# Recurrent projections of the token mixer taken in the order decay, gates, keys, receptance, values, one a level

**Trace summary.** The page is one execution under the profiler, slowest core; times in us unless marked ns, Lnnn a source line. Parts: engine busy times, 40 slices in busy tenths (PEclk is TensorE's granted clock), DMA queues, the critical chain, the costliest instruction groups (busy, mean ns, idle before and its releaser), DMA issues.

```text
span 1797.7 us, 22270 instructions
## 1 busy us (share of the span) xinstructions
PE 1724.2 (96%) x8756; PEld 1407.5 (78%) x8756; DVE 879.6 (49%) x1169; ACT 674.9 (38%) x1017; POOL 130.2 (7%) x126
## 2 busy tenths in 40 slices
PE   7999999999999899999999999969998899999997
PEld 6777778878778788888888778859986688888886
DVE  5633444633436565444335774665345654444333
ACT  5145664225554333332224543453122433333221
POOL 0001002001001000000004000001330200000000
PEclk9999999999999999999999999965999999999998
DMA  5312213322212132223333211200001222232331
GB/s 195 124 65 71 83 59 96 128 82 71 83 60 83 59 118 94 94 94 97 97 100 129 71 59 48 68 9 1 1 19 47 82 83 94 97 103 92 96 97 56
DMA packets 40744, 143.91 MB, mean 80 GB/s; under 512 B 4816, under 2 KB 4832, under 8 KB 40384
## 3 DMA queue, kind: packets, MB, share of 16 engines
q1 hardware_dynamic: 37008, 130.87, 22.5%
q0 software_dynamic: 2192, 8.73, 1.5%
q10 hardware_dynamic: 1440, 2.88, 0.4%
HBM read 140.37 MB, written 2.10 MB: 79 GB/s over the span
## 4 chain that ended last, share of the span: by engine, by line
PE 79%; DVE 14%; ACT 5%; issue 1%; DMA 0%; ACTq 0%; DVEq 0%
PE bank L449 22%; PE bank L450 21%; PE bank L451 21%; PE bank L431 9%; DVE sb_w_low L1113 3%; DVE sb_E L1113 2%; PE bank L437 2%; DVE sb_near L1500 1%; PE bank L667 1%; PE bank L646 1%; ACT sb_E L1829 1%; PE bank L603 1%; ACT sb_w_high L1829 1%; DVE sb_xg_low L1121 1%; DVE sb_x L1113 1%
## 5 line engine op out<-in xcount | busy, mean ns | idle before, releaser
L1113 DVE TENSOR_TENSOR sb_w_low<-sb_raw,sb_w_high 128x1024 fp32r<-128x1024 f32 (+1 forms) x253 | 311.2, 1230 | 389.7 <-ACT sb_w_high L1829 383.6
L449 PE MATMUL bank<-sb_xg_high,sb_w_high 128*128 128x512 f32 x1176 | 469.5, 399 | 24.7 <-DVE sb_xg_low L1121 15.0
L450 PE MATMUL bank<-sb_xg_low,sb_w_high 128*128 128x512 f32 x1176 | 461.9, 393 | 0.0
L451 PE MATMUL bank<-sb_xg_high,sb_w_low 128*128 128x512 f32 x1176 | 461.8, 393 | 0.0
L1829 ACT ACTIVATE sb_w_high<-sb_raw 128x1024 fp32r<-128x1024 f32 (+1 forms) x253 | 263.2, 1040 | 359.2 <-PE bank L451 328.9
L449 PEld LDWEIGHTS bank<-sb_xg_high,sb_w_high 128*128 128x128 f32 x1176 | 223.1, 190 | 92.2 <-issue 32.3
L451 PEld LDWEIGHTS bank<-sb_xg_high,sb_w_low 128*128 128x128 f32 x1176 | 223.1, 190 | 47.7
L450 PEld LDWEIGHTS bank<-sb_xg_low,sb_w_high 128*128 128x128 f32 x1176 | 223.4, 190 | 44.5
L451 PE MATMUL bank<-sb_h_high,sb_w_low 128*128 128x512 f32 x352 | 136.9, 389 | 0.0
L449 PE MATMUL bank<-sb_h_high,sb_w_high 128*128 128x512 f32 x352 | 136.9, 389 | 0.0
L450 PE MATMUL bank<-sb_h_low,sb_w_high 128*128 128x512 f32 x352 | 136.9, 389 | 0.0
(11 more groups left out here) (333 smaller groups left out, 2131.3 us busy)
## 6 DMA issues: line engine op xcount, KB each, us to landing
sb_raw<-w_ffn_in SPq DMA_DIRECT2D x88, 512.0 KB, 3.3
sb_raw<-w_ffn_out SPq DMA_DIRECT2D x32, 512.0 KB, 3.5
sb_raw<-w_tok SPq DMA_DIRECT2D x24, 512.0 KB, 3.4
sb_raw<-w_mix_f SPq DMA_DIRECT2D x18, 512.0 KB, 3.2
sb_raw<-w_rot SPq DMA_DIRECT2D x16, 512.0 KB, 3.6
sb_raw<-w_qk SPq DMA_DIRECT2D x16, 512.0 KB, 3.3
sb_raw<-w_out SPq DMA_DIRECT2D x16, 512.0 KB, 3.2
sb_raw<-w_ffn_out SPq DMA_DIRECT2D x16, 384.0 KB, 3.1
```

The lines of the kernel that those rows point to most:

```text
L449: e.matmul(out, w[0], v[0], start=first, stop=False)
L450: e.matmul(out, w[0], v[1], start=False, stop=False)
L451: return e.matmul(out, w[1], v[0], start=False, stop=last)
L1113: e.tensor_tensor(out, a, b, op).then_inc(*v.up(*signal))
```

**Starting point.**

| what | us |
| --- | --- |
| median of 3 runs | 1797.5 (1794.08 to 1800.74) |
| the profiled execution's own time | 1799.55 |
| its span | 1797.7 |
| PE busy in the span | 1724.2 (96%) |
| DVE busy | 879.6 (49%) |
| ACT busy | 674.9 (38%) |

**Computes.**

```python
prev = jnp.pad(p_rw, ((0, 0), (1, 0), (0, 0)))[:, :T]
p_rw = p_rw + (prev - p_rw) * rwkv_mu
rr, rk, rv, xw, xa, xg = jnp.split(
    p_rw, [G, 2 * G, 3 * G, 3 * G + RWKV_DECAY_LORA, 3 * G + RWKV_DECAY_LORA + RWKV_A_LORA], axis=-1)
w_log = -jax.nn.softplus(-(rwkv_w0 + jnp.tanh(xw) @ rwkv_w2)) - 0.5
decay = jnp.exp(-jnp.exp(w_log))
a = jax.nn.sigmoid(rwkv_a0 + xa @ rwkv_a2)
g_r = jax.nn.sigmoid(xg) @ rwkv_g2
kk = split_heads(rk * rwkv_k_k)
kk = kk / jnp.maximum(jnp.sqrt(jnp.sum(kk * kk, axis=-1, keepdims=True)), 1e-12)
rk = rk * (1.0 + (a - 1.0) * rwkv_k_a)
r_h, k_h, v_h = split_heads(rr), split_heads(rk), split_heads(rv)
o_r = rwkv7_scan(r_h, split_heads(decay), k_h, v_h, kk, split_heads(a))
```

**Patch.** The projections go in the order 6, 7, 2, 3, 0, 1, 4, 5 (decay and rate, gate, keys, receptance, values), one in each of the levels 0 to 7. What followed from level 6 on is put into levels 1 to 9. New homes for three arrays (`sigma`, `a_gate`, and `cum` in `square`) and for the key squares let this happen while the normalised input is still being read. Three of the exponentials are written over `cum` and `sigma` instead of `rE` and `tmp`. The number of the operations stays what it was.

```diff
+RWKV_ORDER = (6, 7, 2, 3, 0, 1, 4, 5)
...
-    values, projections = mixer_group(1), mixer_tiles(*range(2, 10))
+    values, projections = mixer_group(1), mixer_tiles(*(2 + f for f in RWKV_ORDER))
...
 # TensorE
         def fill_gla(n):
             if n < 2:
                 next(values_g)
+            if n < 8:
                 next(projections)
-            elif n < 6:
-                next(projections)
-                if n in (2, 4):
-                    next(projections)
-                if n == 5:
-                    p.mark("xg read", MIX_NORM)
-            else:
-                next(operand_prep)
+            if n == 2:
+                decay_and_gate_in()
+            if n == 4:
+                gate_out()
+                key_norm()
+            if n == 7:
+                p.mark("xg read", MIX_NORM)
+            if n == 8:
+                key_turned()
 
         linear_attention("gla", fill_gla)
-        for _ in operand_prep:
-            pass
+        bonus_sums()
...
 # VectorE
+        def decay_sums():
+            v.wait_ge(*of("sigma", 1))
+            for f in range(2):
+                scan(m.cum[:, f, :], m.sigma[:, f, :], "sigma summed", f)
+            tt(before, m.cum, m.sigma, ALU.subtract, "sigma before")
...
         def fill_gla(n):
             if n < 2:
                 next(values_g)
-                if n == 0:
-                    finish_hgrn()
+            if n == 0:
+                finish_hgrn()
+            if n == 4:
+                decay_sums()
+            if n == 5:
+                key_floor()
+            if n < 8:
                 next(projections)
-            elif n < 6:
-                next(projections)
-                if n in (2, 4):
-                    next(projections)
-            else:
-                next(operand_prep)
+            if n == 8:
+                keys()
+            if n == 9:
+                receptance()
...
 # ScalarE
+        def gates():
             for f in range(2):
                 for what, out, bias in (("sigma", m.sigma, "rwkv_w0"), ("a gate", m.a_gate, "rwkv_a0")):
                     a.wait_ge(*of(what + " in", f))
                     act(out[:, f, :], bank(what, f)[:, :], what, f, func=ACT.Sigmoid, bias=mem.col(bias, f))
+            a.wait_ge(*of("rwkv mixed", 7))
             act(m.mixed[:, 7, :], m.mixed[:, 7, :], "rwkv sigmoid", func=ACT.Sigmoid)
...
+        def decay_exps():
             a.wait_ge(*of("sigma before"))
             act(m.eB, m.cum, *STEP, func=ACT.Exp, scale=-HALF_E)
-            act(m.rE, m.cum, *STEP, func=ACT.Exp, scale=HALF_E)
-            act(m.tmp, m.tmp, "rwkv exps", func=ACT.Exp, scale=-HALF_E)
...
+            act(m.cum, m.cum, *STEP, func=ACT.Exp, scale=HALF_E)
+            act(m.sigma, m.sigma, "rwkv exps", func=ACT.Exp, scale=-HALF_E)
...
         def fill_gla(n):
             if n < 2:
                 next(values_g)
-                if n == 0:
-                    finish_hgrn()
+            if n == 0:
+                finish_hgrn()
+            if n == 1:
+                decay_in()
+            if n == 2:
+                bend_gate("gla")
+            if n == 3:
+                gates()
+            if n == 4:
+                key_squares()
+            if n == 5:
+                decay_exps()
+                gate_out()
+            if n < 8:
                 next(projections)
-            elif n < 6:
-                next(projections)
-                if n in (2, 4):
-                    next(projections)
-            else:
-                next(operand_prep)
-            if n == 4:
-                bend_gate("gla")
+            if n == 7:
+                key_spread()
```

More of the change, by code:

```diff
@@ L267, in mixers @@
         m.y_pool = r.room("y_pool", 2, SEQ)
-        m.ga = r.room("ga", SEQ)
+        gate_at = r.at
+        m.a_gate = r.room("a_gate", 2, SEQ)
+        m.ga = region(gate_at, end).room("ga", SEQ)
+        rwkv_at = r.at + 4 * TT * G
         m.y_tok = {name: r.room(f"y_{name}", TT, G) for name in ("hgrn", "rwkv", "gla")}
@@ L297, in mixers @@
         m.tokA, m.tokB = r.room("tokA", TT, 512), r.room("tokB", TT, 512)
-        r = region(tok_at, phase_at)
-        m.sigma, m.cum, m.a_gate, m.tmp = (r.room(n, 2, SEQ) for n in ("sigma", "cum", "a_gate", "tmp"))
+        m.sigma, m.cum = region(rwkv_at, end).room("sigma", 2, SEQ), self.square
         m.eB = region(rotary_at, xg_at).room("eB", 2, SEQ)
@@ L854, in rwkv_steps, with decay_and_gate_in @@
         def rwkv_steps():
-            for f in range(8):
+            for f in RWKV_ORDER:
                 projected("rwkv", f, "rwkv landed", f)
                 yield
-        def operand_steps():
-            yield
+        def decay_and_gate_in():
             for f in range(2):
@@ L865, in operand_steps, with gate_out @@
                     group(banks[i][:, :], [(m.lora[r, 0, blk(f)], m.mixed[r, 6, :])], what + " in", f)
[L866 to L872, removed]
+        def gate_out():
             for half in range(2):
@@ L878, in operand_steps, with key_norm, key_turned @@
                           "gate out", half)
+        def key_norm():
+            i = take(("key norm",), ("key floored",))
+            p.wait_ge(*of("key squares"))
+            for t in range(TT):
+                for f in range(2):
+                    at = 4 * t + 2 * f
+                    group(banks[i][:, at:at + 2], [(m.mixed[:, 4 + f, blk(t)], mem.table("same_head")[:, 0:P:64])],
+                          "key norm")
+        def key_turned():
             for f in range(2):
@@ L882, in operand_steps, with bonus_sums @@
                 transposes(i, [flat(m.kI)[:, blk(2 * t + f)] for t in range(TT)], "key turned", f)
-            yield
-            yield
-            yield
+        def bonus_sums():
             i = take(("bonus",), ("bonus",))
@@ L892, in operand_steps @@
                           "bonus in")
-            yield
-        projections, operand_prep = rwkv_steps(), operand_steps()
+        projections = rwkv_steps()
         def fill_gla(n):
@@ L1599, in rwkv_steps @@
         def rwkv_steps():
-            for f in range(8):
-                shifted = m.shifted[:, f % 2, :]
+            for k, f in enumerate(RWKV_ORDER):
+                shifted = m.shifted[:, k % 2, :]
                 use()
                 v.wait_ge(*of("rwkv", f))
-                if f >= 2:
-                    v.wait_ge(*of("rwkv own", f - 2))
+                if k >= 2:
+                    v.wait_ge(*of("rwkv own", RWKV_ORDER[k - 2]))
                 tt(shifted, bank("rwkv", f)[:, :], mem.inv_rms, ALU.mult, "rwkv landed", f)
@@ L1610, in rwkv_steps, with key_floor @@
                 yield
-        rr, rk, kk, eI = m.mixed[:, 0:2, :], m.mixed[:, 2:4, :], m.bI, m.rE
-        def operand_steps():
-            yield
+        rr, rk, kk = m.mixed[:, 0:2, :], m.mixed[:, 2:4, :], m.bI
+        before, eI = m.sigma, m.cum
+        def decay_sums():
+            v.wait_ge(*of("sigma", 1))
+            for f in range(2):
+                scan(m.cum[:, f, :], m.sigma[:, f, :], "sigma summed", f)
+            tt(before, m.cum, m.sigma, ALU.subtract, "sigma before")
+        def key_floor():
             norms = small[:, 176:192]
@@ L1618, in operand_steps, with keys @@
             ts(norms, bank("key norm")[:, 0:16], 1e-24, None, ALU.max, ALU.bypass, "key floored")
[L1619 to L1623, removed]
+        def keys():
+            v.wait_ge(*of("xg read", MIX_NORM))
             for f in range(2):
@@ L1627, in operand_steps, with receptance @@
                     "key scaled", f)
-            yield
             v.wait_ge(*of("a gate", 1))
             v.wait_ge(*of("rwkv exps"))
-            tt(m.kkE, kk, m.tmp, ALU.mult, *STEP)
+            tt(m.kkE, kk, before, ALU.mult, *STEP)
             tt(m.bI, kk, m.a_gate, ALU.mult, *STEP)
             stt(m.bI, m.bI, -1.0, eI, ALU.mult, ALU.mult, *STEP)
-            yield
+        def receptance():
             for f in range(2):
-                ts(m.tmp[:, f, :], m.a_gate[:, f, :], 1.0, mem.col("rwkv_k_a", f), ALU.subtract, ALU.mult, *STEP)
-                stt(rk[:, f, :], m.tmp[:, f, :], 1.0, rk[:, f, :], ALU.add, ALU.mult, *STEP)
+                ts(m.a_gate[:, f, :], m.a_gate[:, f, :], 1.0, mem.col("rwkv_k_a", f), ALU.subtract, ALU.mult, *STEP)
+                stt(rk[:, f, :], m.a_gate[:, f, :], 1.0, rk[:, f, :], ALU.add, ALU.mult, *STEP)
                 stt(m.sigma[:, f, :], rr[:, f, :], mem.col("rwkv_r_k", f), rk[:, f, :], ALU.mult, ALU.mult, *STEP)
-            yield
+            v.wait_ge(*of("key turned", 1))
             tt(m.kI, rk, eI, ALU.mult, *STEP)
             tt(m.rE, rr, m.eB, ALU.mult, "rE")
-            yield
-        projections, operand_prep = rwkv_steps(), operand_steps()
+        projections = rwkv_steps()
         def fill_gla(n):
@@ L1651, in fill_gla @@
                 next(values_g)
-                if n == 0:
-                    finish_hgrn()
-                next(projections)
-            elif n < 6:
```

(43 more changed lines are left out.)

**Outcome.** The edit cost 0.53% of the run time.

| what | before, us | after, us |
| --- | --- | --- |
| median of 4 runs each | 1796.75 | 1809.6 (1805.43 to 1810.46) |
| the profiled execution's own time | 1799.55 | 1809.98 |
| its span | 1797.7 | 1808.2 |
| from the first landed RWKV projection to the first "gla" value product | 94.9 | 104.2 |
| from there to the end of the inverse (first copy of W2T) | 121.4 | 120.6 |

The changed kernel takes 1.0053 times as long as the kernel before, 95% interval 1.0039 to 1.0067: 0.5% slower, about 9.5 us. The last two lines of the table are differences of start times on the chain of waits (1111.44, 1206.34 and 1327.70 us before; 1111.64, 1215.83 and 1336.45 after). So nearly all of the loss, 9.3 us, arises inside the levels of "gla", ahead of the value products.

What follows compares the result with a forecast made beforehand. It took VectorE and ScalarE alternating to bound the "gla" levels, then TensorE at clock 0.50. About 14 us more, less 2.7, 0.5 and 3.5 back, net about 7 later, with the same 45 us behind: 1804.5 us, within 1790 to 1812.

Steps and rivals of the forecast that it cites:

- The levels are held by the alternation of VectorE and ScalarE: Up to 1,206 us the "gla" levels wait on these two engines in turn, with TensorE ahead of them.
- what stands behind them is bound by TensorE at the granted clock of 0.50: Value products, bonus sums and first products of the inverse run back to back on TensorE; the same 45 us expected.
- About 14 us more in the levels: Operand work moved into the "gla" levels adds 14 us until the last factors are made.
- gates 4.5: ScalarE's table load, four sigmoids and one more, ahead of the weight split: about 5 us, about 4.5 exposed.
- exponentials and gate copies 4: ScalarE's three decay exponentials and two copies of the gate product: 4.5 us, about 4 exposed.
- bending the gate 2: ScalarE bends the gla gate ahead of the weight split, exposing about 2 us.
- VectorE's sums 3.7: VectorE's two scans and the difference behind them add 3.7 us to level 4.
- 2.7 at the last exponential: About 2.7 us come back because the last exponential no longer stands behind the sigmoids.
- 0.5 at the key floor: In the "gla" levels, 0.5 us comes back for the key floor.
- 3.5 at the last scores: 3.5 us come back: the 3.19 us bank wait shrinks because scaled keys come right behind the factors.
- Net 7 us later at the value products: The "gla" value products, behind the levels, start about 7 us later on balance.
- The strongest other side: Units in levels 6 and 7 keep TensorE's clock full into the value products: about 22 us gained, 1782 us.

**Why the prediction came out as it did.**

The kernel became 0.53% slower (1796.75 to 1809.6 us), and the main cause is where the change put ScalarE's operand work. In three levels (block sizes) of the second linear attention, "gla", it stands ahead of the weight split that VectorE waits for. VectorE's waits for weight splits went from 3.3 to 14.8 us, and the first value product, which follows the levels, starts 9.3 us later. A second holder lies under the first: the sigmoids and gate copies also free PSUM banks that TensorE needs next. The two have to be lifted together. With ScalarE's work of these three levels moved behind their dense work alone the kernel took 1.0047 of the kernel before; with only TensorE's small products for the gates moved, so that no bank is waited for, 1.0063; with both kinds of move, those products a little later still, 1.0005, which is about 8.6 of the 9.5 us back.

- *The levels are held by the alternation of VectorE and ScalarE, and what stands behind them is bound by TensorE at the granted clock of 0.50, before and after.* Right. VectorE and ScalarE alternate on the chain of waits up to the value products. From there to the end of the inverse it was 121.4 us before and 120.6 after, and the clock read 0.53 and 0.50 over the 42 us behind the start of the value products. With surplus matmuls in TensorE's idle time ahead of them, the first part of the stretch (value products, bonus sums, first products of the inverse) took 14.18 us in place of 23.35.
- *About 14 us more in the levels: gates 4.5, exponentials and gate copies 4, bending the gate 2, VectorE's sums 3.7.* Right in kind, a little small: VectorE waited 5.00 and 4.01 us in the two levels, 11.5 us more in all for weight splits where 10.5 was forecast, and the sums took 3.85. Of the difference, 0.7 us is the tanh, which the change puts ahead of the split of level 1 (a wait of 3.43 us, 2.71 before) and which the forecast left out.
- *About 7 us back: 2.7 at the last exponential, 0.5 at the key floor, 3.5 at the last scores.* Somewhat too much. The wait for the last exponential fell from 3.99 to 1.36 us, as forecast, and by difference about 0.5 us is left for the key floor. From the last factors to the value products it went from 8.4 to 5.6 us, 2.9 back and not 3.5: the value products now also wait for VectorE's last operand operation of level 8, since its signal that the near scores are done stands behind it. That wait was missed; with the signal set earlier the products followed ScalarE's last copies of the far scores.
- *Net 7 us later at the value products, 1804.5 in all.* It was 9.3 us there and 9.5 by the ratio. The step that was off is the size of the net term: 11.5 us + 3.85 against 6 back, in place of 10.5 + 3.7 against 6.7. The prediction gave its largest chance, 0.48, to a change within 0.5%; the measured 0.53% lies just beyond, where it gave 0.37, and its interval (0.39 to 0.67%) covers both.
- What the prediction did not see is the second holder. It costs nothing as the kernel stands, but it decides what a repair brings. The prediction spoke of VectorE's waits alone, from which a repair by reordering ScalarE would follow. That repair took 11.4 us off VectorE's waits for splits and put 9.7 us of waits for TensorE in their place, as TensorE stood 9.45 us at a bank until the first sigmoid.
- *The strongest other side: the clock stays full and the whole 45 us halve, 22 us.* It did not come about: TensorE idled 8.84 us behind the last unit and its scores. Its price wasn't reached either when that idle time was filled. With TensorE kept busy by 11 surplus matmuls the kernel gained 12.6 us, and the clock fell again 11 us into the stretch.

The intent, operands early, did not pay here: in the changed kernel VectorE idled 18.75 us between the last operand and its first mask of the inverse (12.61 before), while TensorE was at its products without a gap. ScalarE's presets of the inverse, behind the bonus sums, ended last:

```profile
1241.07 0.69 DVE L1121 TENSOR_TENSOR sb_AT<-bank,sb_mixer 128x512 f32<-128x512 f32 x1 [18.75 <-ACT sb_XT L1840]
```

TensorE's clock in the changed kernel fell while it idled 8.84 us, up to 1205.05:

```profile
1199.00:1202.00 3.00, 0.00 (x0) 0.00 (x0) 2.00 (x2) 1.68 (x3) 0.00 (x0) 0.64 0.00 0
1202.00:1205.00 3.00, 0.00 (x0) 0.00 (x0) 2.00 (x4) 1.78 (x2) 0.00 (x0) 0.50 0.48 131
```

The Trainium skill, "TensorE: Matmul & The Clock Gate", section "What's actually happening", says that the clock is gated by how busy the array has been, at 1.2 GHz when idle and 2.4 GHz when busy. The idle side agrees with the trace: the clock fell to 0.64 and 0.50 in these 8.84 us. The busy side does not, if busy is read as the profile has it: from 1,232 to 1,258 us PE is busy for 26.00 us of 26.00, and the granted clock is 0.50.

**What to carry to other kernels.**

When work is moved forward into the gaps of an in-order engine, look at what stands behind it on that engine and at what its inputs occupy meanwhile. A product issued a level ahead of its reader holds its PSUM bank for that level, and with banks taken in turn the taker whose turn falls on that bank stops the whole TensorE stream. If a reordering that should bring 10 us brings 1, read the list of waits again before dropping the theory: a second wait of nearly the same length may stand under the first (here 9.7 us under 11.4). Moving operands ahead brings little where the stretch behind them is bound by another engine, as here by TensorE at 0.50.

**What the runs showed of the hardware.**

The granted clock can fall while TensorE shows no idle time. With surplus matmuls ahead, the value products ran 9 us at 1.00, and at the first products of the inverse the windows went from 1.00 to 0.52 with 3.00 us of 3.00 busy in both. What makes it fall there isn't shown. Eleven matmuls of 128x512 that nobody reads made the changed kernel 12.6 us faster, and with them it is even a little faster than the kernel before (ratio 0.9972 to 0.9995). The kernel before wasn't run with such a fill, so this says nothing for the change itself.
